# Expert weights of a mixture-of-experts layer: 2 MB halves against 4 MB transfers of eight neighbouring rows

## What was changed

An expert's gate, up and down weights are each one transfer of 4 MB, in which a partition receives eight neighbouring rows (32 KB). To this end the ring's slots are laid out so that the two halves of a matrix are neighbours (`SLOT_AT`), and the regions of the odd positions too, but for the gate, whose two halves stay apart in memory and remain two transfers of 16 KB to a partition, now every other 16 KB of DRAM. The first two experts, position 2 and the last one still load in halves, in the same new row order. A whole matrix is loaded once both of its halves have been released (`gu_done`, `y_done`). The hidden units are numbered to match: the gate and up products read their weights in runs of four floats out of eight, and the gathering of tokens and the biases are laid out accordingly. GpSimd passes on the arrivals of those halves for which TensorE waits by the new semaphores.

```diff
-            return odd_slot[role] if odd else ROLE_SLOT[role] * SLOT_COLS
+            return odd_slot[role] if odd else SLOT_AT[ROLE_SLOT[role]] * SLOT_COLS
...
             def load_role(role, e, odd):
-                w = d[ROLE_INPUT[role]][0].rearrange("e (h p j) n -> e h p (j n)", h=2, j=4)
+                w = d[ROLE_INPUT[role]][0].rearrange("e (p h j) n -> e h p (j n)", h=2, j=4)
...
+            def load_pair(pair, e, odd):
+                w = d[ROLE_INPUT[PAIR_ROLES[pair][0]]][0].rearrange("e (p j) n -> e p (j n)", j=KC)
+                at = weights_at(PAIR_ROLES[pair][0], odd)
+                src = w[bass.ds(e, 1), :, :].rearrange("e p n -> p (e n)")
+                sp.dma_start(main[:, at:at + 2 * SLOT_COLS], src).then_inc(odd_pair[pair] if odd else even_pair[pair], 16)
...
+            def load_even(p, ahead):
+                done = blocks_through(p, ahead - 2)
+                e = expert_at(p, ahead)
+                sp.wait_ge(gu_done, done)
+                load_pair(GATE, e, odd=False)
+                load_pair(UP, e, odd=False)
+                sp.wait_ge(y_done, done)
+                load_pair(DOWN, e, odd=False)
+
+            def load_odd(p, ahead):
+                done = blocks_through(p, ahead - 2)
+                e = expert_at(p, ahead)
+                sp.wait_ge(gu0_used, done)
+                load_role(G0, e, odd=True)
+                sp.wait_ge(gu_done, done)
+                load_pair(UP, e, odd=True)
+                load_role(G1, e, odd=True)
+                sp.wait_ge(y_done, done)
+                load_pair(DOWN, e, odd=True)
...
-            with sp.Fori(0, N_EXPERTS // 2 - 2) as pair:
-                load_expert(pair * 2, 2, odd=False)
-                load_expert(pair * 2, 3, odd=True)
-            load_expert(N_EXPERTS - 4, 2, odd=False)
-            load_expert(N_EXPERTS - 4, 3, odd=True, last=True)
+            load_halves(0, 2, odd=False)
+            load_odd(0, 3)
+            with sp.Fori(0, N_EXPERTS // 2 - 3) as pair:
+                load_even(pair * 2, 4)
+                load_odd(pair * 2, 5)
+            load_even(N_EXPERTS - 4, 2)
+            load_halves(N_EXPERTS - 4, 3, odd=True, last=True)
...
+            def pass_on(pair, position):
+                for role in PAIR_ROLES[pair]:
+                    if position % 2 == 0:
+                        pool.wait_ge(ring_full[ROLE_SLOT[role]], 16 * (ROLE_EARLIER[role] + 1 + position // 2))
+                    elif position == N_EXPERTS - 1 and role == D1:
+                        for i in range(2):
+                            pool.wait_ge(last_down[i], 16)
+                    else:
+                        pool.wait_ge(odd_full[role], 16 if position == 1 else 32)
+                pool.sem_inc(odd_pair[pair] if position % 2 else even_pair[pair], 16)
...
-                    quarters = x3[:, b, :].rearrange("p (h c u v) -> p h u c v", h=2, u=2, v=2)
+                    quarters = x3[:, b, :].rearrange("p (c h u v) -> p h u c v", h=2, u=2, v=2)
...
                 def arrived(role):
...
+                    elif role in (G0, U0, D0):
+                        if odd:
+                            pe.wait_ge(odd_pair[PAIR_OF[role]], p * 8 + 8)
+                        else:
+                            pe.wait_ge(even_pair[PAIR_OF[role]], p * 8 + 16)
...
-                            last = pe.matmul(gu_bank[at:at + CAP, :], xg_chunk(k), weights(role, k, f),
-                                             start=(k == 0), stop=(k == KC - 1))
+                            hidden = row(role, k % 4).rearrange("p (c g j) -> p g c j", g=2, j=4)[:, f, :, :]
+                            last = pe.matmul(gu_bank[at:at + CAP, :], xg_chunk(k), hidden, start=(k == 0), stop=(k == KC - 1))
```

More of the change, by code:

```diff
@@ L181 @@
 ROLE_SLOT = [i % SLOTS for i in ROLE_FOLLOWS]
+GATE, UP, DOWN = range(3)
+PAIR_ROLES = [(G0, G1), (U0, U1), (D0, D1)]
+PAIR_OF = [GATE, UP, GATE, UP, DOWN, DOWN]
+SLOT_AT = [0] * SLOTS
+for _place, _role in enumerate(role for pair in PAIR_ROLES for role in pair):
+    SLOT_AT[ROLE_SLOT[_role]] = _place
 SLOT_COLS = 4 * D_MODEL
@@ L200, in trunk_kernel @@
                      ("memT_mem", KC * SEQ), ("mem_mem", TB * D_MODEL),
+                     ("dqk", KC * SEQ), ("dv", TB * 512), ("lt_mem", 1024),
                      ("km", KC * SEQ), ("vm", TB * D_MODEL),
-                     ("dqk", KC * SEQ), ("dv", TB * 512), ("lt_mem", 1024),
                      ("kv_mem", 2048), ("xT_mem", KC * SEQ),
@@ L212, in trunk_kernel @@
             region[name] = main[:, start[name]:start[name] + cols]
-        (ring, conv_out, sz, memT_mem, mem_mem, km, vm, dqk, dv, lt_mem, kv_mem, xT_mem, ln_mem, m1_mem, at_mem, x_sb,
+        (ring, conv_out, sz, memT_mem, mem_mem, dqk, dv, lt_mem, km, vm, kv_mem, xT_mem, ln_mem, m1_mem, at_mem, x_sb,
          tail_mem, conv_in) = (region[n] for n, _ in main_cols)
@@ L224, in trunk_kernel @@
         itab = sb("itab", 2 * TABLE + 2 * N_EXPERTS + 1, I32)
-        slots = [ring[:, s * 4096:(s + 1) * 4096].rearrange("p (k n) -> p k n", k=4) for s in range(SLOTS)]
+        slot_mem = [ring[:, SLOT_AT[s] * SLOT_COLS:(SLOT_AT[s] + 1) * SLOT_COLS] for s in range(SLOTS)]
+        slots = [mem.rearrange("p (k n) -> p k n", k=4) for mem in slot_mem]
         x3 = x_sb[:, :].rearrange("p (b n) -> p b n", b=TB)
@@ L276, in trunk_kernel @@
         ln_g, ln_b = ln_mem[:, 0:D_MODEL], ln_mem[:, D_MODEL:2 * D_MODEL]
-        ln3_at = ROLE_SLOT[G0] * SLOT_COLS
+        ln3_at = weights_at(G0, False)
         ln3_g, ln3_b = ring[:, ln3_at:ln3_at + D_MODEL], ring[:, ln3_at + D_MODEL:ln3_at + 2 * D_MODEL]
@@ L361, in trunk_kernel @@
         y_sb = tail_mem[:, 0:512]
-        ebias = tail_mem[:, 512:1024].rearrange("p (w n) -> p w n", w=2)
+        ebias = tail_mem[:, 512:1024]
         hT = kst[:, K_UT:K_UT + 256].rearrange("p (j f s) -> p j f s", j=4, f=2)
@@ L365, in trunk_kernel @@
         alpha_eye = kst[:, K_CM:K_CM + P]
-        bias_raw = m1_mem[0:2 * N_EXPERTS, :].rearrange("p (w c j) -> p w j c", w=2, j=4)
+        bias_raw = m1_mem[0:2 * N_EXPERTS, :].rearrange("p (c j) -> p j c", j=KC)
         T_P, T_E, T_CUM, T_ORDER, T_LAST = 0, TABLE, 2 * TABLE, 2 * TABLE + N_EXPERTS, 2 * TABLE + 2 * N_EXPERTS
@@ L389, in trunk_kernel @@
         odd_full = [sem(f"odd_full{role}") for role in range(6)]
+        even_pair = [sem(f"even_pair{i}") for i in range(3)]
+        odd_pair = {i: sem(f"odd_pair{i}") for i in (UP, DOWN)}
         ring_used = sem("ring_used")
@@ L484, in _ @@
                 if half is None:
-                    dst = ring[:, (i % SLOTS) * 4096:(i % SLOTS + 1) * 4096].rearrange("p (k n) -> p k n", k=KC)
+                    dst = slot_mem[i % SLOTS].rearrange("p (k n) -> p k n", k=KC)
                 else:
@@ L526, in load_last_down @@
             def load_last_down(e):
-                w = d["exp_w_down"][0].rearrange("e (h p i j) n -> e h p i (j n)", h=2, i=2, j=2)
+                w = d["exp_w_down"][0].rearrange("e (p h i j) n -> e h p i (j n)", h=2, i=2, j=2)
                 at = weights_at(D1, True)
@@ L532, in load_last_down, with expert_at, load_halves @@
                     sp.dma_start(main[:, cols], w[bass.ds(e, 1), 1, :, i, :].rearrange("e p n -> p (e n)")).then_inc(last_down[i], 16)
-            def load_expert(p, ahead, odd, last=False):
+            def expert_at(p, ahead):
+                return sp.value_load(itab[0:1, bass.ds(p + (T_ORDER + ahead), 1)], min_val=0, max_val=N_EXPERTS - 1)
+            def load_even(p, ahead):
                 done = blocks_through(p, ahead - 2)
-                e = sp.value_load(itab[0:1, bass.ds(p + (T_ORDER + ahead), 1)], min_val=0, max_val=N_EXPERTS - 1)
+                e = expert_at(p, ahead)
[14 more added lines that the diff above has]
+                load_pair(DOWN, e, odd=True)
+            def load_halves(p, ahead, odd, last=False):
+                done = blocks_through(p, ahead - 2)
+                e = expert_at(p, ahead)
                 sp.wait_ge(gu0_used, done)
@@ L618, in _ @@
             pool.sem_inc(gselT_ready, 1)
+            def pass_on(pair, position):
[8 more added lines that the diff above has]
+                pool.sem_inc(odd_pair[pair] if position % 2 else even_pair[pair], 16)
+            pass_on(GATE, 0)
+            pass_on(UP, 0)
+            pass_on(DOWN, 0)
+            pass_on(UP, 1)
+            pass_on(DOWN, 1)
+            pass_on(GATE, 2)
+            pass_on(UP, 2)
+            pass_on(DOWN, 2)
+            pass_on(UP, N_EXPERTS - 1)
+            pass_on(DOWN, N_EXPERTS - 1)
             root(8, rstd_fin[0])
@@ L787, in _ @@
             for w, n in enumerate(["exp_b_gate", "exp_b_up"]):
-                act.dma_start(m1_mem[0:2 * N_EXPERTS, HALF * w:HALF * (w + 1)],
-                              d[n][0].rearrange("e (f c) -> (e f) c", f=2)).then_inc(ld_bias, 16)
+                act.dma_start(m1_mem[N_EXPERTS * w:N_EXPERTS * (w + 1), :], d[n][0]).then_inc(ld_bias, 16)
             empty_T("mixT", 0, xT)
```

(33 more changed lines are left out.)

## What the kernel has to compute

```python
# x: (256, 1024) -> router -> top 4 of 32 experts, softmax over the chosen logits
def clamped_swiglu(h_gate, h_lin):
    h_gate = jnp.minimum(h_gate, SWIGLU_LIMIT)
    h_lin = jnp.clip(h_lin, -SWIGLU_LIMIT, SWIGLU_LIMIT)
    return h_gate * jax.nn.sigmoid(SWIGLU_ALPHA * h_gate) * (h_lin + 1.0)

def expert_block(args):            # w_gate[e], w_up[e], w_down[e]: 1024 x 1024 float32
    xb, e = args
    h = clamped_swiglu(xb @ w_gate[e] + b_gate[e], xb @ w_up[e] + b_up[e])
    return h @ w_down[e] + b_down[e]
# y = sum over the chosen experts of gate * expert(x);  x = LN(alpha * x + y)
```

## Baseline

| | |
|---|---|
| median of three runs | 1222.14 us |
| the profiled execution | 1222.16 us |
| its span in the trace | 1220.3 us |
| mean granted clock of TensorE | 0.952 |
| TensorE busy | 1074.5 us (88%) |
| VectorE, ScalarE busy | 314.7 us (26%), 188.5 us (15%) |
| moved by DMA | 446.45 MB, of which the experts' weights 402 MB |

### One profiled run, no edit

One profiled execution on the slowest core, in us unless ns is written; L12 is line 12 of the kernel. 1 busy time (PEld: TensorE's weight loads), 2 busy tenths in 40 slices (PEclk: granted clock), 3 DMA queues, 4 the chain that ended last, 5 costly groups with the idle time before them and its releaser, 6 DMA issues.

```text
span 1220.3 us, 19780 instructions
## 1 busy us (share of the span) xinstructions
PE 1074.5 (88%) x7593; PEld 487.8 (40%) x7594; DVE 314.7 (26%) x980; ACT 188.5 (15%) x431; POOL 23.4 (2%) x32
## 2 busy tenths in 40 slices
PE   7999999999889999879796979796979797888886
PEld 6776874964423333323232323232323232322322
DVE  1857433222512222212121212121212121212123
ACT  0231431120111111111010101110101110101111
POOL 0110010100000000000000000000000000000000
PEclk9999999999999999999899989898979898989898
DMA  9743140588899999999999999999999999999996
GB/s 356 262 173 138 70 167 15 207 317 346 326 428 429 426 428 430 429 428 428 429 428 429 430 428 428 427 429 428 429 430 429 428 429 428 429 428 430 430 428 260
DMA packets 44904, 446.45 MB, mean 366 GB/s; under 512 B 6976, under 2 KB 7568, under 8 KB 20176
## 3 DMA queue, kind: packets, MB, share of 16 engines
q1 hardware_dynamic: 40784, 442.30, 86.4%
q10 hardware_dynamic: 4096, 3.82, 1.0%
HBM read 445.06 MB, written 1.05 MB: 366 GB/s over the span
## 4 chain that ended last, share of the span: by engine, by line
PE 53%; DMA 39%; DVE 4%; issue 2%; DVEq 1%; ACT 1%; SPq 1%; ACTq 0%; PEldq 0%
DMA main<-in_exp_w_up_dram 38%; PE bank L1422 18%; PE bank L931 7%; PE bank L1480 6%; PE bank L921 6%; PE bank L1270 2%; PE bank L1189 2%; PE bank L1348 2%; PE bank L1462 1%; PE bank L980 1%; DVEq L1985 1%; PE bank L961 1%; DVE kst L1991 1%; DVE main L1988 1%; DVE main L1978 1%
## 5 line engine op out<-in xcount | busy, mean ns | idle before, releaser
L1422 PE MATMUL bank<-main 128*32 128x512 f32 x3008 | 383.1, 663 | 106.4 <-DMA main<-in_exp_w_up_dram 101.4
L1422 PEld LDWEIGHTS bank<-main 128*32 128x32 f32 x3008 | 113.6, 120 | 369.2 <-issue 368.2
L1480 PE MATMUL bank<-main,kst 128*32 128x512 f32 x1504 | 180.6, 598 | 16.8 <-DVE kst L1991 16.8
L1978 DVE TENSOR_TENSOR main<-bank,main 128x256 f32<-128x256 f32 x94 | 39.6, 421 | 572.4 <-PE bank L1462 572.4
L1393 PE MATMUL bank<-main 64*128 64x512 f32 x384 | 95.4, 615 | 0.7 <-ACT main L869 0.7
L849 ACT ACTIVATE main<-bank 128x512 f32<-128x512 f32 x46 | 27.5, 598 | 437.5 <-PE bank L1422 437.1
L931 PE MATMUL bank<-main 128*128 128x512 f32 x192 | 84.0, 593 | 0.3 <-ACT main L723 0.3
L1480 PEld LDWEIGHTS bank<-main,kst 128*32 128x32 f32 x1504 | 39.3, 109 | 90.4 <-issue 64.3
L921 PE MATMUL bank<-main 128*128 128x256 f32 x320 | 70.6, 380 | 0.0
L921 PEld LDWEIGHTS bank<-main 128*128 128x128 f32 x320 | 60.4, 190 | 8.8 <-issue 0.8
L1348 PE MATMUL bank<-main,kst 128*32 128x256 f32 x752 | 52.3, 389 | 2.9 <-DVE kst L1889 2.0
(11 more groups left out here) (305 smaller groups left out, 738.7 us busy)
## 6 DMA issues: line engine op xcount, KB each, us to landing
main<-in_exp_w_gate_dram SPq DMA_DIRECT2D x64, 2048.0 KB, 32.3
main<-in_exp_w_up_dram SPq DMA_DIRECT2D x64, 2048.0 KB, 36.8
main<-in_exp_w_down_dram SPq DMA_DIRECT2D x63, 2048.0 KB, 38.5
main<-in_w_in_dram SPq DMA_DIRECT2D x6, 2048.0 KB, 21.6
main<-in_xa_wk_dram SPq DMA_DIRECT2D x2, 2048.0 KB, 11.1
main<-in_w_out_dram SPq DMA_DIRECT2D x2, 2048.0 KB, 11.1
main<-in_xa_wv_dram SPq DMA_DIRECT2D x2, 2048.0 KB, 10.5
main<-in_xa_wq_dram SPq DMA_DIRECT2D x2, 2048.0 KB, 13.1
```

The costliest lines, as they stand in the source:

```text
L1422: last = pe.matmul(gu_bank[at:at + CAP, :], xg_chunk(k), weights(role, k, f), start=(k == 0), stop=(k == KC - 1))
L1480: last = pe.matmul(y_bank[at:at + CAP, :], hT[:, j, f, :], weights(role, j, h), start=(f == 0 and pair == 0), stop=(f == 1 and pair == 1))
L1978: return tt(dst, gT[:, :, w, :, :], b.unsqueeze(3).broadcast_to([P, 4, 2, CAP]), ALU.add)
```

## Forecast, written ahead of the run

The prediction took the stream of expert weights through full DMA engines as the bound. A cheaper fixed cost per piece gave 5 us less, all else costing nothing: 1217 us from 1222.14 us, range 1207 to 1228 us.

## On the chip

New time over old: 0.9953, so close to no change.

The changed kernel takes 1217.14 us (median of five runs, 1215.85 to 1217.83) against 1222.14 us, which is also the median of the kernel before over five runs. The ratio is 0.9953, 95% interval 0.9942 to 0.9963: 5.0 us faster. The profiled execution's span is 1215.3 us.

The account below looks back on a forecast made before the run.

Parts of the forecast that it names:

- The bound: From about 335 us to the end, the expert weights' stream at 428 GB/s sets the time; TensorE has 100 us to spare.
- The fixed cost of a piece: In the expert weights' stream, 31 ns per piece; 32 KB pieces save at most 15 us, estimated at a third, 5 us.
- The count of pairs: In the expert weights' stream, about 140 of 191 halves go in pairs.
- The queue: In the expert weight loads, releases come at most some 5 us later, with 32 us queued ahead; it shouldn't run dry.
- Reading the weights in runs of four floats: In the gate and up products, no cost; the gather's short runs already take 389 ns against 380 ns for contiguous reads.
- The strongest way to the other side: The 51 singly loaded halves stream at 372 GB/s, 38 us more in all, about 1255 us; chance of slower 0.20.
- The tail: In the last expert, still loaded in halves, the 34 us from its first up half's landing to the end should stay.

## Afterwards

### Why the forecast of 1217 us held, and which of its terms did not

**The cause.** The kernel became 5.0 us faster (1222.14 to 1217.14 us) because the DMA engines, which are full for the last 850 us and set the end, pay a fixed cost of 8 to 10 ns for each contiguous piece that they move, and the change halves the number of pieces for 70 of the matrices: 560 fewer on each engine, 4.5 to 5.6 us. In the profiles the stretch from the 100th to the 440th MB took 788.2 us instead of 793.7 us. In later runs, all on one chip, the change took 1218.29 us and the kernel before 1222.77 us. With each of these matrices cut again into 16 KB pieces the kernel took 1222.16 us (as two transfers) and 1222.54 us (as one) there; with 8 KB pieces it took 1232.99 us.

**The bound: right.** The forecast said that only the rate of the weights' stream moves the end, TensorE having 100 us to spare. The rate went from 428.4 to 431.4 GB/s over those 340 MB (428 to 432 from 600 to 800 us); TensorE waited 124 us for weights instead of 101 us, and no time was lost by it. With pieces of 8 KB instead of 16 KB the kernel took 10.5 us more, which 10 ns for each of 1120 extra pieces would give as 11.2 us: what the stream loses, the end loses.

**The fixed cost of a piece: missed by a factor of three to four.** It was put at 31 ns, from a line through the full stream of 16 KB pieces (428 GB/s) and the rate of an early stretch, 372 GB/s, taken as that of 4 KB pieces. That gave up to 15 us, and a third of it was taken with no number behind the third but the remark that small pieces were mixed in. It measured 8 to 10 ns. The early rate was the mistake: it is not the rate of a full queue. The DMA view of that stretch, 100 to 200 us of the kernel before:

```profile
DMA  0002899920000399000000000003799993210000
DMA packets 3095, 11.90 MB, mean 119 GB/s; under 512 B 144, under 2 KB 144, under 8 KB 3088
```

The queue ran dry between three bursts. Of the 3095 packets 2816 are 4 KB pieces, so mixed traffic hardly counts, and the unrounded share (0.321) gives 370 GB/s, hardly less. But the first sixteen pieces of each burst, as many as there are engines, took 649 to 777 ns on average, and they lift the mean of a 4 KB piece to 175 ns where its median is 159 ns. The line charged this cost of starting on an empty queue to every piece. The records of the kernel before would have given 8 to 13 ns: 16 KB in 613 ns and 4 KB in 159 ns leave 7.7 ns by a straight line, 16 KB and 8 KB (313 ns) leave 13 ns. So the total was close by luck: an overestimate met a discount that nothing had sized.

From 16 KB to 32 KB a piece gains 603 ns for 16,384 bytes, which is 27.2 GB/s on one engine and 435 GB/s on sixteen. The Trainium skill, in "DMA: Bandwidth & Descriptors", section "Where 436 GB/s comes from", puts the ceiling of the sixteen ports at 435.2 GB/s; by that, the trace agrees. An estimate from that ceiling is that longer pieces could raise the 431.4 GB/s reached here by at most another 0.9%. The same page, in "Why small descriptors are slow (HBM only)", names a fixed cost of about 3 cycles per packet on a bus inside the engine; with the 850 MHz that the page gives for the fabric this would be 3.5 ns, an estimate. The 8 to 10 ns of these runs are more, and the measurement decides.

**The count of pairs: right.** 140 of 191 halves were said to go in pairs, and the profile has 70 transfers of 4 MB.

**The queue: right.** Later releases were said to cost nothing, since 32 us of data lay ahead of each transfer. About 24 us still lie ahead of the tightest kind of whole matrix, by median, and with the same releases but two transfers of 16 KB pieces for each matrix the kernel took 0.9993 of the time before. By how much the releases came later was not measured.

**Reading the weights in runs of four floats: right.** It was expected to be free. The median product took 592 ns before and after. The mean fell from 663 to 632 ns because fewer products ran at the 1.2 GHz level of the clock, where one takes 1062 ns; without those the means are 597 and 593 ns.

**The strongest way to the other side: did not come.** Halves that take every other 16 KB of DRAM were feared to stream at 372 GB/s, for 1255 us. Their pieces took 613 ns, as those of one 2 MB run do, and with the 70 whole matrices loaded as such halves too the kernel took 1222.16 us, no more than before.

**The tail: right within a microsecond, but it ends on another wait.** The forecast said that the 34 us from the landing of the last expert's first up half to the end would stay. From the start of that expert's products to the end it was 33.9 us instead of 34.4 us. Those first products took 5.34 us in place of 6.21 us, with a granted clock of 0.75 and 0.82 in the two stretches of 4 us from 1180 us, where it had been 0.54 and 0.61 in those from 1184 us. TensorE then waited for the second up half, 0.37 us in this profile and 1.67 us in a second one of the same kernel, where the tail was 35.2 us. In the kernel before it didn't wait there. From the landing of that second half to the end it was 24.2 to 24.3 us in both profiles, so the end still follows the stream.

What stays open is about 1 us at the start of the expert part: TensorE's granted clock fell there in both profiles of the change (0.53 to 0.62 over a stretch of 4 us) and in the one with 8 KB pieces, and not in the three others taken (the kernel before, and 16 KB pieces as one and as two transfers).

### What to carry to other kernels

Where a kernel streams for most of its time, count the pieces that each DMA engine handles and multiply by the fixed cost that the traces show (8 to 10 ns here): that bounds what a larger piece can give, and it is small once pieces are 16 KB, at most 1.6% of 613 ns. Take that cost from the median durations of packets of known size in a full queue (8 to 13 ns here), not from the mean rate of a stretch in which the queue runs dry. Merging transfers without making their pieces longer gave nothing, and later, coarser releases are free as long as other transfers still wait in the queue.

### What the runs showed of the hardware beyond what was expected

- The cost per piece is about the same in both directions: from 16 KB to 8 KB it was 9.6 ns, from 16 KB to 32 KB 10.0 ns in one execution and 7.9 ns in another.
- The first pieces after the queue ran dry take far longer than the rest: the first sixteen 4 KB pieces of three bursts took 649 to 777 ns on average, where the median is 159 ns.
- 70 transfers of 4 MB in place of 140 of 2 MB, with the same pieces, made no difference (1222.54 us against 1222.16 us), though each engine closes a transfer with a packet recorded at 9 ns.
- Durations of packets can't simply be added: their sum was 101.1% of the time with 8 KB pieces and 100.5% in the change, and by the sum the 8 KB pieces would have cost 14.6 us more than those of 16 KB where 10.5 us were measured.
- Pieces of 16 KB run at the same 613 ns whether they follow one another in DRAM or leave out every other 16 KB.
